# Load order of x and w_ada, rounded products for sums and masks, and half-array products in a decoder layer

## The diff under test

It loads the first three w_ada units ahead of x and multiplies them before the diagonals are built, computes the T5 bias ahead of the transposes, and issues all query and key weights ahead of units 8 to 10. The small loads of mask, head rows and lambdas move from ScalarE's queue to GpSimd's. The cumulative sums are split into a rounded high and a low part, and they and the mask (now minus a power of two) enter the scores by fp32r products. Products whose moving side has 64 columns are issued as two products on halves of the weight columns. One pair of VectorE's w_ada products moves behind later work, and one ScalarE copy is issued ahead of another.

```diff
-            for kb in range(TT):
-                sp.dma_start(xr[:, kb, :], x_in[:, kb, :]).then_inc(x_loaded[kb], 16)
-            for a in range(ADA1):
-                load_ada(a)
-            load_q(0)
-            load_k(0)
+            for a in range(A_SLOTS):
+                load_ada(a)
+            for kb in range(TT):
+                sp.dma_start(xr[:, kb, :], x_in[:, kb, :]).then_inc(x_loaded[kb], 16)
+            for a in range(A_SLOTS, ADA1):
+                load_ada(a)
+            for g in range(2):
+                load_q(g)
+                load_k(g)
             for a in range(8, 11):
                 load_ada(a)
-            load_q(1)
-            load_k(1)
+            sp.wait_ge(q_rows_mm, 2)
+            for a in ASIDE:
+                load_ada(a)
             sp.wait_ge(qw_mm, KD)
...
+            # VectorE
+            dve.wait_ge(silu_row_ready, 1)
+            ada_tiles(2 * A_SLOTS)
             dve.wait_ge(own_sum_mm, 1)
...
+            dve.wait_ge(bias_hi_done, 1)
+            V.tensor_tensor(bias_lo[:, :], ps[:, 6, :], bias_hi[:, :].bitcast(F32), ALU.subtract).then_inc(bias_lo_done, 1)
             for k in range(4):
                 ada_tiles(2)
                 xt_low(2 * k)
                 xt_low(2 * k + 1)
+                if k == 1:
+                    forget_weights(0)
...
-                V.tensor_tensor_scan(cum_rows[forget, :], ones[forget, 0:1].to_broadcast([FOX_HEADS, T]), fl[forget, 0, :], 0.0,
-                                     ALU.mult, ALU.subtract).then_inc(cum_ready, 1)
+                steps.after(V.tensor_tensor_scan(fl[forget, 1, :], ones[forget, 0:1].to_broadcast([FOX_HEADS, T]), fl[forget, 0, :], 0.0,
+                                                 ALU.mult, ALU.subtract))
+                steps.after(V.tensor_copy(cum_rows[forget, :], fl[forget, 1, :]))
+                V.tensor_tensor(cum_rows[CUM_LOW_ROW:CUM_LOW_ROW + FOX_HEADS, :], fl[forget, 1, :], cum_rows[forget, :].bitcast(F32),
+                                ALU.subtract).then_inc(cum_ready, 1)
...
+            # TensorE
+            def by_halves(dst, weights, moving, start, stop):
+                for half in range(2):
+                    rows = slice(half * OWN, (half + 1) * OWN)
+                    done = mm(dst[rows], weights[:, rows], moving, start=start, stop=stop, skip_group_check=True)
+                return done
...
                     mm(dst, cum_heads[:, b, :], cum_rows[:, 0:width], start=True, stop=False, skip_group_check=True)
-                    mm(ps[:, n % 2, b * P:width], ident[:, :], mask[:, :], start=False, stop=False, skip_group_check=True)
+                    mm(ps[:, n % 2, b * P:width], ident_r[:, :], mask[:, :], start=False, stop=False, skip_group_check=True)
...
-                    done = mm(ps[:, 0, u * OWN:(u + 1) * OWN], wv_diff[:, d, u * P:(u + 1) * P], gt_diff[:, d, :, u, :],
-                              start=(d == 0 and u == 0), stop=(d == KD - 1), skip_group_check=True)
+                    done = by_halves(ps[:, 0, u * OWN:(u + 1) * OWN], wv_diff[:, d, u * P:(u + 1) * P], gt_diff[:, d, :, u, :],
+                                     d == 0 and u == 0, d == KD - 1)
...
-            act.wait_ge(h2_ready, 1)
-            act.activation(h2[:, :, 1, :], h2[:, :, 0, :], ACT.Copy).then_inc(h2_twice, 1)
             query_copy(0)
+            act.wait_ge(h2_ready, 1)
+            act.activation(h2[:, :, 1, :], h2[:, :, 0, :], ACT.Copy).then_inc(h2_twice, 1)
```

More of the change, by code:

```diff
@@ L38 @@
 LAMBDA_INIT = 0.8 - 0.6 * math.exp(0.0)
-MASKED = -1e30
+MASKED = -(2.0 ** 100)
 REMOVED = -3e38
@@ L44 @@
 BIAS_ROWS = BIAS_LOW_ROW + 33
+CUM_LOW_ROW, ONE_LOW_ROW, CUM_ROWS = 64, 96, 104
 A_SLOTS, UV_SLOTS = 3, 11
@@ L167, in build_layer @@
         xo = sb("xo", [P, HALF])
-        q_t, mask, cum_rows, cum_heads, spread, probs, product, diag, gate2, x1_rows, keys_sb = region(
+        q_t, mask, cum_rows, cum_heads, spread, probs, ident_r, product, diag, gate2, x1_rows, keys_sb = region(
             "turn", 14 * KB,
-            [(0, "q_t", [P, PAIRS, P], F32), (2 * KB, "mask", [P, P], F32), (2 * KB + 512, "cum_rows", [ONE_ROW + FOX_HEADS, T], F32),
-             (4 * KB + 512, "cum_heads", [ONE_ROW + FOX_HEADS, TT, P], F32), (6 * KB + 512, "spread", [P, TT, P], F32),
-             (8 * KB + 512, "probs", [P, sum(P * (b + 1) for b in BLOCKS)], F32)],
+            [(0, "q_t", [P, PAIRS, P], F32), (2 * KB, "mask", [P, P], F32R), (2 * KB + 512, "cum_rows", [CUM_ROWS, T], F32R),
+             (4 * KB + 512, "cum_heads", [CUM_ROWS, TT, P], F32R), (6 * KB + 512, "spread", [P, TT, P], F32),
+             (8 * KB + 512, "probs", [P, sum(P * (b + 1) for b in BLOCKS)], F32), (13 * KB + 512, "ident_r", [P, P], F32R)],
             [(0, "product", [P, D], F32), (4 * KB, "diag", [P, DIAGS, max(GROUPS), OWN], F32), (8 * KB, "gate2", [P, HALF], F32),
@@ L241, in build_layer @@
         vec_loaded, keys_loaded, xo_loaded, lam_loaded = (sem(n) for n in ("vec_loaded", "keys_loaded", "xo_loaded", "lam_loaded"))
-        bias_loaded, forget_loaded, places_loaded = (sem(n) for n in ("bias_loaded", "forget_loaded", "places_loaded"))
+        bias_loaded, mask_loaded, forget_loaded, places_loaded = (sem(n) for n in ("bias_loaded", "mask_loaded", "forget_loaded", "places_loaded"))
         x_loaded = [sem(f"x_loaded{i}") for i in range(TT)]
@@ L329, in load_o @@
                 sp.dma_start(wo_sb[:, 2 * i:2 * i + 2, :], w_o[:, 2 * i:2 * i + 2, :]).then_inc(wo_loaded[i], 16)
[L331 removed]
+            for a in range(A_SLOTS):
                 load_ada(a)
[L333 to L334 removed]
+            for kb in range(TT):
[5 more added lines that the diff above has]
+                load_k(g)
             for a in range(8, 11):
                 load_ada(a)
[L337 to L338 removed]
+            sp.wait_ge(q_rows_mm, 2)
+            for a in ASIDE:
+                load_ada(a)
             sp.wait_ge(qw_mm, KD)
[L340 removed]
+            sp.dma_start(wv_diff[:, :, :], w_v[0]).then_inc(wv_loaded[0], 16)
+            sp.dma_start(wv_fox[:, :, :], w_v[1]).then_inc(wv_loaded[1], 16)
+            for a in range(13, 16):
                 load_ada(a)
[L342 to L346 removed]
             sp.wait_ge(qw_mm, 2 * KD)
@@ L354, in _ @@
             sp.dma_start(w_pq0[:, :, :, :], w_pq[0]).then_inc(pq_loaded[0], 16)
-            load_ada(19)
             sp.wait_ge(g_mm, KD // 2)
             load_o(1)
-            for a in range(20, ADA_UNITS):
+            for a in range(19, ADA_UNITS):
                 load_ada(a)
@@ L395, in _ @@
             pool.wait_ge(bias_loaded, 48)
+            pool.dma_start(heads_raw[:, :, :], heads_in).then_inc(mask_loaded, 16)
+            pool.dma_start(mask_raw[:, :], mask_in).then_inc(mask_loaded, 16)
+            pool.dma_start(lam_row[:, :, :], bass.AP(lams.tensor, 0, [[0, P], [64, 4], [1, 64]])).then_inc(lam_loaded, 16)
+            pool.dma_start(fl_bias[:, 0:1], b_f).then_inc(forget_loaded, 16)
+            pool.dma_start(own_at[:, :], own_in).then_inc(forget_loaded, 16)
+            pool.dma_start(places[:, :], places_in).then_inc(places_loaded, 16)
             steps.after(nc.gpsimd.tensor_copy(relb_hl[:, :], relb[:, :]))
@@ L405, in _ @@
             nc.gpsimd.memset(q_t[:, :, :], 0.0).then_inc(consts_ready, 1)
-            nc.gpsimd.memset(cum_rows[:, :], 1.0).then_inc(consts_ready, 1)
+            nc.gpsimd.tensor_copy(cum_rows[:, :], ones[0:CUM_ROWS, 0:1].to_broadcast([CUM_ROWS, T])).then_inc(consts_ready, 1)
+            pool.wait_ge(mask_loaded, 32)
+            nc.gpsimd.tensor_copy(cum_heads[:, :, :], heads_raw[:, :, :]).then_inc(table_ready, 1)
+            nc.gpsimd.tensor_copy(mask[:, :], mask_raw[:, :]).then_inc(table_ready, 1)
             pool.wait_ge(y_mm, 1)
@@ L467, in _ @@
             act.wait_ge(gain_ready, 1)
[L468 to L472, removed]
             act.wait_ge(bias_mm, 1)
             act.activation(bias_hi[:, :], ps[:, 6, :], ACT.Copy).then_inc(bias_hi_done, 1)
-            for k in range(5, KD):
+            for k in range(3):
+                keys_high(k)
                 first_mods(k)
+            keys_high(3)
+            for k in range(3, KD - 1):
+                keys_high(k + 1)
+                first_mods(k)
+            first_mods(KD - 1)
             def query_rows_out(g):
@@ L497, in qw_high @@
             def qw_high(g):
-                if g == 1:
+                if g == 0:
+                    act.wait_ge(table_ready, 4)
+                else:
                     act.wait_ge(scores_mm, TT)
@@ L552, in _ @@
                 probs_high(n)
-            act.wait_ge(cum_ready, 2)
+            act.wait_ge(cum_ready, 3)
             for kb in range(TT):
@@ L697, in forget_weights @@
                 V.tensor_tensor(wfl_lo[:, part, :], wfl_gained[:, part, :], wfl_hi[:, part, :].bitcast(F32), ALU.subtract).then_inc(wfl_ready, 1)
+            dve.wait_ge(silu_row_ready, 1)
+            ada_tiles(2 * A_SLOTS)
+            dve.wait_ge(own_sum_mm, 1)
```

(52 more changed lines are left out.)

47 lines of the change are left out of this document (13 added, 34 removed).

## The program it belongs to

```python
mod = silu(c) @ w_ada + b_ada                       # w_ada is 1024 x 6144
h = rmsnorm(x, g_pre_mix) * (1 + sc1) + sh1
qd, kd, vd, qf, kf, vf, fl = split(h @ w_in)
# 4 differential heads: T5 bias, two softmaxes each, p0 - lam * p1, rmsnorm per head
# 8 forgetting heads:
s_f = qf @ kf.T * scale + cum_q[:, None] - cum[None, :]   # cum = cumsum(log_sigmoid(fl + b_f))
p_f = softmax(where(causal, s_f, NEG_INF))
y = concat(o_d, o_f) @ w_o
x = x + gt1 * rmsnorm(y, g_post_mix)
h = rmsnorm(x, g_pre_ffn) * (1 + sc2) + sh2
q = h @ w_pq                                        # 8 heads, two halves of 128
# top 16 of each half's 128 key scores, top 16 of the 256 sums, softmax g
a = gelu(peer_u[ids] @ h); out = (g * a) @ peer_v[ids]
x = x + gt2 * rmsnorm(out, g_post_ffn)
```

## Baseline

| | |
|---|---|
| median of 3 runs | 407.96 us (407.68 to 409.71) |
| profiled execution | 407.91 us, span of its slowest core 406.1 us |
| busy, share of the span | TensorE 67%, weight loads 43%, VectorE 58%, ScalarE 23%, GpSimd 17% |
| transfers | 121.10 MB, mean 298 GB/s |
| chain that ended last | DMA 46%, TensorE 30%, VectorE 14%, issue 4% |
| of the chain, gathers of expert rows | 35% |

### Profiler output for the unedited kernel

How to read it: one execution, slowest core, us unless ns; L and a number is a source line. 1 busy time by engine, 2 the same in 40 slices (tenths; PEclk the granted TensorE clock), 3 DMA queues, 4 the chain that set the end, 5 groups by cost and what they waited for, 6 DMA issues and landing times.

```text
span 406.1 us, 4121 instructions; the slowest of 8 cores (399.6 to 406.1 us)
## 1 busy us (share of the span) xinstructions
PE 274.0 (67%) x1520; PEld 174.8 (43%) x1520; DVE 233.6 (58%) x549; ACT 93.7 (23%) x198; POOL 69.8 (17%) x96
## 2 busy tenths in 40 slices
PE   3192589999999999988794793246542266533553
PEld 1181149698799998448691361012110011101110
DVE  1379527857687426547343984596445955444453
ACT  4454217427314252212400300110001100000002
POOL 5300000000000000000723042232421333222000
PEclk9997588999899999999658696866867866676985
DMA  7988999999587996892799999999999999999980
GB/s 176 351 215 299 304 306 324 313 340 327 193 260 241 318 327 249 266 355 118 237 312 324 333 343 340 344 342 352 340 316 319 346 341 344 332 351 341 345 319 26
DMA packets 18646, 121.10 MB, mean 298 GB/s; under 512 B 2147, under 2 KB 2659, under 8 KB 5570
## 3 DMA queue, kind: packets, MB, share of 16 engines
q0 software_dynamic: 9360, 67.36, 48.6%
q1 hardware_dynamic: 8672, 53.03, 39.6%
q10 hardware_dynamic: 594, 0.44, 0.8%
HBM read 120.57 MB, written 0.26 MB: 298 GB/s over the span
## 4 chain that ended last, share of the span: by engine, by line
DMA 46%; PE 30%; DVE 14%; issue 4%; POOL 2%; ACT 2%; SPq 1%; POOLq 0%; DVEq 0%
DMA uv_rows<-in_peer_uv,ids 35%; DMA wq_fox<-in_w_q 6%; PE ps L1003 4%; PE ps L1004 4%; PE ps L1005 4%; PE ps L1285 4%; DVE uv_rows L964 3%; DMA xr<-in_x_in 3%; DVE a_raw L677 3%; POOL uv_rows L418 2%; DMA a_raw<-in_w_ada 2%; PE ps L1199 2%; PE ps L1061 2%; PE ps L1115 2%; PE ps L1138 2%
## 5 line engine op out<-in xcount | busy, mean ns | idle before, releaser
L1285 PE MATMUL ps<-uv_rows,diag 128*64 128x512 f32 x256 | 87.7, 843 | 91.7 <-DVE diag L976 91.7
L964 DVE CUSTOM_DVE_ANT_0 uv_rows<-uv_rows,ps 128x1024 f32<-128x1024 f32 x64 | 77.4, 1220 | 81.8 <-DMA uv_rows<-in_peer_uv,ids 81.7
L418 POOL DMA_INDIRECT uv_rows<-in_peer_uv,ids x64 | 60.7, 949 | 299.9 <-DVE ids L946 181.1
L1285 PEld LDWEIGHTS ps<-uv_rows,diag 128*64 128x64 f32 x256 | 23.1, 191 | 153.4 <-DVE diag L976 107.3
L677 DVE CUSTOM_DVE_ANT_0 a_raw<-a_raw,silu_row 128x1024 f32<-128x1024 f32 x44 | 51.7, 1218 | 4.2 <-DMA a_raw<-in_w_ada 4.2
L621 ACT ACTIVATE act_sb<-dots 128x4 f32<-128x4 f32 (+2 forms) x19 | 3.9, 205 | 168.2 <-DVE dots L964 168.2
L1245 PEld LDWEIGHTS ps<-h,w_pq 128*128 128x128 f32 x192 | 28.2, 239 | 1.6 <-issue 1.6
L1245 PE MATMUL ps<-h,w_pq 128*128 128x64 f32 x192 | 28.4, 323 | 0.0
L1003 PE MATMUL ps<-xt_hi,qw_hi 128*128 128x512 f32 (+3 forms) x64 | 21.3, 333 | 0.0
L1004 PE MATMUL ps<-xt_lo,qw_hi 128*128 128x512 f32 (+3 forms) x64 | 21.0, 328 | 0.0
L1005 PE MATMUL ps<-xt_hi,qw_lo 128*128 128x512 f32 (+3 forms) x64 | 20.8, 325 | 0.0
(11 more groups left out here) (250 smaller groups left out, 427.3 us busy)
## 6 DMA issues: line engine op xcount, KB each, us to landing
a_raw<-in_w_ada SPq DMA_DIRECT2D x22, 1024.0 KB, 14.6
w_pq<-in_w_pq SPq DMA_DIRECT2D x4, 2048.0 KB, 17.5
wo_sb<-in_w_o SPq DMA_DIRECT2D x4, 1024.0 KB, 12.5
xr<-in_x_in SPq DMA_DIRECT2D x4, 512.0 KB, 9.7
wq_diff<-in_w_q SPq DMA_DIRECT2D x2, 1024.0 KB, 12.4
wk_diff<-in_w_k SPq DMA_DIRECT2D x2, 1024.0 KB, 19.3
wq_fox<-in_w_q SPq DMA_DIRECT2D x2, 1024.0 KB, 24.2
wk_fox<-in_w_k SPq DMA_DIRECT2D x2, 1024.0 KB, 29.2
```

Of the source, the lines that this page charges most:

```text
L418: pool.indirect_dma_start(uv_rows[:, n % UV_SLOTS, :], None, peer_uv, bass.IndirectOffsetOnAxis(ap=ids[:, n:n + 1], axis=0)).then_inc(uv_l ...
L964: V.tensor_tensor_reduce(uv_rows[:, slot, 0:D], uv_rows[:, slot, 0:D], ps[:, 5:7, :].rearrange("p a n -> p (a n)"), 1.0, 0.0, ALU.mult, AL ...
L1285: done = mm(ps[half * OWN:(half + 1) * OWN, 0, :], diag[:, g % DIAGS, e, :], uv_rows[:, slot, D + half * HALF:D + (half + 1) * HALF], star ...
```

## Forecast, written ahead of the run

Mostly TensorE's chain bounds the kernel up to the gathers at 191 us, the unchanged gathers after. Gains of 2.5 (start), 4, 2.2, 0.7, 0.8 (products) and 0.5 us (copy) sum to 10.7, taken as 10: 398.0 us, range 393.5 to 403.0.

## Measured

Change in run time: -0.77%.

The changed kernel took 405.7 us (median) against 408.89 us for the kernel before in the same comparison: a ratio of 0.9923, 95% interval 0.9894 to 0.9951. It is some 3 us faster, where 10 us were forecast. Executions in which the cores of one die were granted a lower clock and ran longer are left out of every ratio.

The account below looks back on a forecast made before the run.

Parts of the forecast that it names:

- I take 10 us: Whole kernel: the first gather starts 10 us earlier, taken from a sum of 10.7 us with some lost.
- 0.7 us lost to the transfers: Up to the first gather: some of the 10.7 us is lost as transfers must keep up, leaving 10 us.
- the swapped copy: Before the first choice: issuing one ScalarE copy ahead of another gives some 0.5 us.
- strongest case against itself: Up to the first gather: x's delay stays, last w_ada units, not TensorE, set the gathers' start; 411 us.
- sums and masks: Scores of all four blocks: some 5 us by the chain, about 1 us as rounded products; 4 us gained.
- the differential values: Differential heads' 64-column value products: 7.3 us, against 5.1 us as halves for the forgetting heads; 2.2 us gained.
- the turned products: Products issued as halves: about 0.7 us gained for the turned probabilities and 0.8 us for the turned queries.
- 2.5 us gained: Start: 8 us lost to later x against 6.9 us of products, 1.6 us of wait, some 2 us idle.
- The 8 us: Start: x lands about 8 us later with 3 MB ahead of it, estimated at 298 GB/s.

## Afterwards

### Why the prediction was wrong

**The main cause.** The changed kernel was 0.8% faster than before instead of 2.4% because the order of the later transfers (from the query weights on) and VectorE's order of the w_ada products (from unit 8 on), changed together, let the transfers run dry, on the slowest core from 112 to 122 us, and the late w_ada units then arrived up to 9.6 us after VectorE was ready for them, which cost the slowest core some 8 us. With both later orders put back and all else as changed the ratio to the kernel before went from 0.9923 to 0.9798; with the start put back too (x ahead of all w_ada units) it was 0.9768, that is 397.94 us, 9.7 us faster than before. With only an eighth of each of units 16 to 23 transferred (its result is then not the layer's), and the orders as changed, it was 397.89 us.

**The mechanism, step by step.** The ring of w_ada units has three slots. Unit 16 can be asked for only when unit 13 is multiplied, and on core 4, the slowest of the changed kernel, that moved from 108.2 us before to 117.4 us, because a pair of products ahead of the first row maximum and one ahead of the last had gone to later places. w_o and w_pq stand behind unit 16 on SyncE's queue, so nothing at all was asked for from 103.6 to 119.8 us. From 122.5 us on the transfers had no gap, 13 MB stood between the first late request and the last unit, and VectorE's products, with the scaled differential outputs behind them in program order, followed the transfers. TensorE waited 5.1 us for the shift of the second sub-layer, which comes from these units, and then ran slower: the granted clock was 0.50 (the lower level, 1.2 GHz) from 170 to 175 us. From the first product with the shift to the first gather it took 23.1 us on this core, 21.6 to 23.1 us on the six cores that had waited 3.4 to 6.8 us, and 19.9 us on the two that had waited 1.7 and 1.9 us; with both later orders put back it is 20.0 us on every core. So the late units cost the slowest core some 8 us, 5.1 of wait and 3.1 of clock. The Trainium skill's page "DMA: Bandwidth & Descriptors", section "Anatomy of one DMA — SWDGE (gpsimd) path", which follows a transfer issued by GpSimd, says that DMA engines do not wait on semaphores: a semaphore wait happens on the issuing sequencer before dispatch, and the engines just consume their queues. For SyncE's queue the trace agrees: once what had been asked for by 103.6 us had landed, 0 to 7 GB/s moved from 112.5 to 120 us, while SyncE waited for the slot.

**Neither order alone is the cause.** With VectorE's order alone put back the ratio was 0.9967, since VectorE then waited 5.2 to 8.8 us for unit 8, held up behind 8 MB of query and key weights. With the order of transfers alone put back it was 0.9928, since VectorE left the ring closed until 118.7 us all the same. The two have to agree.

**"I take 10 us", with 0.7 us lost to the transfers.** This is the step that failed: the gains summed to 10.7 us, and the need of the transfers to keep up was priced at the rest. Of the 10.7 us 8.2 were for the products and the swapped copy, and a kernel with these but with the start and both later orders of before was 9.7 us faster: the products gave more than forecast, not less. But the prediction saw that the last w_ada unit already came 2.64 us late, and priced the transfers at under 1 us without following the ring through the changed order; the late units cost 8 us on the slowest core. VectorE's waits for w_ada units after 110 us rose from 1.1 to 11.1 us a core on average, and the stretch from the inverse of the differential norm to the shift grew from 19.1 to 25.0 us. The prediction had this mechanism in its strongest case against itself (x's delay not made up, the last w_ada units and not TensorE setting when the gathers start), at 411 us; that was too dear, since a part of the products' gain was kept.

**The products: 7.7 us forecast up to the norm of the differential heads** (4 for sums and masks, 2.2 for the differential values, 0.7 and 0.8 for the turned products). The kernel with the changed products and all orders as before shortened the stretch from the forget gate's weights to the norm by 7.8 us, from 100.0 to 92.2 us. Within it the differential values were mis-sized: the forecast took the 5.1 us of the forgetting heads' products, but they took 4.0 us, a gain of 3.3 instead of 2.2 us. So the others gave 4.5 instead of 5.5 us, and that the sum came out is in part luck. The Trainium skill's page "TensorE: Matmul & The Clock Gate", section "Part 3: Packing small matmuls — row/col tiling", says that small products on different column groups can run concurrently. The trace fits that: 64 products of the whole width took 7.3 us, 128 on halves 4.0 us, at a granted clock of 1.00 before; no run here separates concurrency from a shorter weight load. Behind the norm the swapped copy was priced at 0.5 us; from the first product with the shift of the second sub-layer to the first gather the time fell by 1.1 us, from 21.1 us (on seven of the eight cores) to 20.0 us, and some 0.4 us of that are the turned PEER queries in halves (1.1 to 0.7 us).

**The start: "2.5 us gained".** This was wrong too, but was not what decided. x came later than assumed: the diagonals moved from 16.8 to 28.6 us on the mean of the cores, 12 us and not 8. The 8 us didn't follow from its own numbers: 3 MB at 298 GB/s are 10 us, which leaves 0.5 us of gain and not 2.5. With the new start alone the diagonals came at 26.0 us. The weights of the forget gate, which open TensorE's steady stretch, were then ready at 46.9 to 48.1 us on one core of each pair and at 52.1 to 52.9 us on the other, against 45.7 to 49.1 us before. In the changed kernel this loss lay ahead of a stretch that waited for the transfers: putting the start back alone gave 0.9965 instead of 0.9923, no gain. The new start alone on the kernel before gave 0.9985, no difference.

**The balance.** In the changed kernel the weights of the forget gate came 2.7 us later, the stretch to the norm was 11.0 us shorter, the stretch to the shift 5.9 us longer and the rest 0.9 us shorter, together 3.3 us on the mean of the cores. The time goes by the slowest core, whose first gather moved only from 192.4 to 191.8 us in the profiled executions. Its end moved from 406.1 to 403.9 us, so 1.6 of these 2.2 us came behind the first gather, where the prediction expected nothing; no run shows why.

**What stays open.** Why the stretch from forget weights to norm is shorter with the new start (89.0 to 89.4 us) than with the old one (92.2 to 92.6 us) was not tried. A part is clock, as two kernels show that have the changed products and both later orders as before: on core 4 of the one with the new start the second half of the products with the forget gate's weights took 0.39 to 0.42 us each, after an idle time of 0.42 us, and with the old start 0.63 to 0.65 us, after 3.04 us, with a granted clock of 0.50 of full speed from 45 to 50 us. From the first of them to the query products it was 2.5 against 4.0 us. The other part is not accounted for. Nor was it tried whether the small loads on GpSimd's queue make the difference between the cores of a pair.

### What to carry to other kernels

When transfers go through a ring, find, for every order that changes, the consumer that frees each slot and all the requests that stand behind it on the same queue, and redraw both engines' orders together; either one alone can undo the other. A product that is off TensorE's path may be the one that keeps the transfers fed, so a wait of 2.6 us for the last unit, as in the kernel before, is a warning that a faster path will meet the transfers next. A gain forecast from products should be given with the time at which the last transfer can arrive in the new order.

### What the runs showed of the hardware

On the slowest core of the changed kernel TensorE idled 5.1 us and then took 6.8 us for the 16 products with the shift, at a granted clock of 0.50 from 170 to 175 us (1.2 GHz). On two of its cores, which had idled 1.7 and 1.9 us, they took 3.9 us. In the kernel before it came to them without a pause, and they took 3.8 us at 1.00 (2.4 GHz).

The cores of a pair (0 and 1, 2 and 3, and so on) did not get the same rate: in the rows below core 6 moved 7.2 MB and core 7 6.1 MB in the first 25 us. In the changed kernel one core of each pair had its diagonals at 26.2 to 27.2 us and the other at 29.7 to 30.8 us, and in the profiled execution they ended at 389.8 and 401.9, 403.6 and 392.4, 403.9 and 394.6, 387.5 and 400.0 us. Cores 6 and 7 of the changed kernel, 0 to 200 us in slices of 5 us:

```profile
GB/s 99 339 319 275 399 344 241 328 411 324 292 310 337 338 295 338 375 308 315 336 349 52 25 369 421 341 315 279 344 334 328 321 367 344 242 3 300 426 421 367
```

```profile
GB/s 89 248 303 383 202 296 346 226 184 326 275 309 329 320 385 367 313 315 308 357 339 418 85 5 210 295 306 326 338 305 378 315 338 315 311 433 154 3 123 334
```

At 105 to 110 us core 6 moved 52 and core 7 418 GB/s; at 120 us it was the other way, 421 and 210; at 175 to 180 us 3 and 433. With both at work, from 130 to 170 us, each moved 279 to 378. The Trainium skill's page "HBM Reference", section "Specifications (TRN2)", says that the two cores of a pair share the bandwidth of their HBM domain, about 358 GB/s each, and that one streaming alone reaches some 425; the slices agree.

Such a lead matters for the metric, which goes by the slowest core: the first gather moved 3.3 us on the mean of the cores, and 0.6 us on the latest.
